# Mixture-of-experts trunk on one core: the first two units of the down stage woven over two PSUM banks

### What is the reference?

```python
def expert_ffn(xb, w_gu, b_gu, w_dn, b_dn):
    h = xb @ w_gu + b_gu
    g = jnp.minimum(h[..., 0::2], SWIGLU_LIMIT)
    up = jnp.clip(h[..., 1::2], -SWIGLU_LIMIT, SWIGLU_LIMIT)
    glu = g * jax.nn.sigmoid(SWIGLU_ALPHA * g)
    return ((up + 1.0) * glu) @ w_dn + b_dn

x = layer_norm(DEEPNORM_ALPHA * x + pool_mixer(x, pool_w, pool_scale), mix_ln_g, mix_ln_b)
# each token: its 4 experts of 32, weighted by a softmax of their logits
h = moe_ffn(x, router_w, router_b, w_gu, b_gu, w_dn, b_dn)
x = layer_norm(DEEPNORM_ALPHA * x + h, ffn_ln_g, ffn_ln_b)
```

### Which lines change?

`down` takes a tuple of units. Units 0 and 1 are passed together: both bias matmuls come first, then for each k and each pair of parts the matmul of unit 0 (into `tb[0]`) and that of unit 1 (into `tb[1]`). The waits ahead are those of the last unit, and the last matmul of the call adds to `s_down` for all of its units at once. Units 2 and 3 are still passed singly, in the order of before.

```diff
-            def down(j, n, width):
-                h, k0 = down_unit(n)
-                pe.wait_ge(s_lo, j * DN + n + 1)
+            def down(j, units, width):
+
+                pe.wait_ge(s_lo, j * DN + units[-1] + 1)
+                k0 = down_unit(units[0])[1]
                 pe.wait_ge(s_alo, j * GU + k0 + 4)
-                if n == 0:
+                if k0 == 0:
                     pe.wait_ge(s_yrow, rows_out(j))
                     pe.wait_ge(s_select, j + 1)
-                if k0 == 0:
-                    pe.matmul(tb[h], select[:, :], bias_rows[:, h * 512:(h + 1) * 512], start=True, stop=False)
+                    for n in units:
+                        h = down_unit(n)[0]
+                        pe.matmul(tb[h], select[:, :], bias_rows[:, h * 512:(h + 1) * 512], start=True, stop=False)
                 for k in range(k0, k0 + 4):
-                    end = k == KD - 1
-                    hi, lo = (w_parts[:, part, n % PARTS, k - k0] for part in range(2))
-                    pe.matmul(tb[h], act_parts[:, 0, k], hi, start=False, stop=False)
-                    pe.matmul(tb[h], act_parts[:, 0, k], lo, start=False, stop=False)
-                    last = pe.matmul(tb[h], act_parts[:, 1, k], hi, start=False, stop=end)
-                last.then_inc(s_down, 2 if n == DN - 1 and width == P else 1)
+                    for a, b in ((0, 0), (0, 1), (1, 0)):
+                        for n in units:
+                            h = down_unit(n)[0]
+                            last = pe.matmul(tb[h], act_parts[:, a, k], w_parts[:, b, n % PARTS, k - k0],
+                                             start=False, stop=k == KD - 1 and a == 1)
+                done = len(units) + (DN - 1 in units and width == P)
+                last.then_inc(s_down, done)
...
-                for n in range(DN):
-                    down(j, n, width)
-                    if n == 1:
-                        pe.wait_ge(s_out_of, out_of(j, GU - 1))
-                        turn_x(j + 1)
+                down(j, (0, 1), width)
+                pe.wait_ge(s_out_of, out_of(j, GU - 1))
+                turn_x(j + 1)
+                for n in range(2, DN):
+                    down(j, (n,), width)
```

### Where does the old version spend its time?

The page is one execution under the profiler, slowest core; times in us unless marked ns, Lnnn a source line. Parts: engine busy times, 40 slices in busy tenths (PEclk is TensorE's granted clock), DMA queues, the critical chain, the costliest instruction groups (busy, mean ns, idle before and its releaser), DMA issues.

```text
span 1655.8 us, 34016 instructions
## 1 busy us (share of the span) xinstructions
PE 1568.6 (95%) x12610; PEld 1450.8 (88%) x12610; DVE 830.9 (50%) x1674; ACT 591.2 (36%) x1044; POOL 370.2 (22%) x588
## 2 busy tenths in 40 slices
PE   6949999999999999999999999999999999999970
PEld 6839998989998899999999999999999999999970
DVE  4655444445544445554444455545555555455546
ACT  3423233333333333333333333334333433343332
POOL 1331110212221121222211212222222222222224
PEclk9979999999999999999999999999999999999995
DMA  9566877789877778988888889889999999999935
GB/s 359 219 238 231 285 257 237 281 284 336 291 271 267 269 283 300 336 300 280 279 281 277 297 301 336 297 281 317 321 319 320 319 319 319 320 318 322 325 85 203
DMA packets 230167, 475.15 MB, mean 287 GB/s; under 512 B 12032, under 2 KB 17520, under 8 KB 230144
## 3 DMA queue, kind: packets, MB, share of 16 engines
q1 hardware_dynamic: 214112, 430.90, 72.2%
q0 software_dynamic: 16032, 43.92, 10.6%
HBM read 439.27 MB, written 35.52 MB: 287 GB/s over the span
## 4 chain that ended last, share of the span: by engine, by line
PE 92%; DVE 3%; DMA 2%; ACT 1%; issue 1%; POOL 1%; SPq 0%; POOLq 0%; DVEq 0%
PE pair L536 60%; PE pair L554 7%; PE pair L553 7%; PE pair L552 7%; PE pair L567 4%; PE pair L524 2%; PE pair L548 1%; PE pair L437 1%; PE pair L510 1%; DVE fin L966 1%; PE pair L563 1%; DMA sum_rows<-y_rows 1%; ACT fin L623 1%; DMA scale_b<-mix_scale 1%; PE pair L519 0%
## 5 line engine op out<-in xcount | busy, mean ns | idle before, releaser
L536 PE MATMUL pair<-x_cols,raw 128*128 128x128 f32 (+3 forms) x8192 | 1004.0, 285 | 0.9 <-ACT x_cols L665 0.9
L536 PEld LDWEIGHTS pair<-x_cols,raw 128*128 128x128 f32 x8192 | 994.0, 196 | 10.3 <-issue 8.2
L932 DVE TENSOR_SCALAR inner<-pair,bias_cur 128x160 f32<-128x160 f32 x256 | 98.2, 384 | 623.9 <-PE pair L536 621.6
L918 DVE TENSOR_TENSOR w_parts<-raw,w_parts 128x2048 fp32r<-128x2048 f32 x128 | 292.7, 2287 | 87.9 <-ACT w_parts L711 87.9
L699 ACT ACTIVATE sig<-inner 128x160 f32<-128x160 f32 x256 | 85.8, 335 | 638.1 <-DVE inner L932 638.0
L711 ACT ACTIVATE w_parts<-raw 128x2048 fp32r<-128x2048 f32 x128 | 244.1, 1907 | 105.7 <-DMA raw<-w_dn 69.4
L552 PE MATMUL pair<-w_parts,act_parts 128*128 128x512 f32 x512 | 202.3, 395 | 0.0
L554 PE MATMUL pair<-w_parts,act_parts 128*128 128x512 f32 x512 | 200.1, 391 | 0.0
L553 PE MATMUL pair<-w_parts,act_parts 128*128 128x512 f32 x512 | 199.7, 390 | 0.0
L1090 POOL CAST select<-kc 128x128 fp32r x32 | 9.3, 289 | 705.9 <-PE pair L567 491.3
L1064 POOL DMA_INDIRECT sum_rows<-y_rows,idx_cur x66 | 105.7, 1601 | 79.4 <-ACT y_rows L678 46.0
(11 more groups left out here) (140 smaller groups left out, 934.4 us busy)
## 6 DMA issues: line engine op xcount, KB each, us to landing
raw<-w_gu SPq DMA_DIRECT2D x128, 2048.0 KB, 12.1
raw<-w_dn SPq DMA_DIRECT2D x64, 2048.0 KB, 12.6
x_t<-x SPq DMA_DIRECT2D x8, 512.0 KB, 6.3
x_rows<-x_t SPq DMA_DIRECT2D x8, 512.0 KB, 3.0
sum_rows<-y_rows SPq DMA_DIRECT2D x8, 512.0 KB, 3.4
fin<-sum_rows SPq DMA_DIRECT2D x8, 512.0 KB, 7.6
out<-fin SPq DMA_DIRECT2D x8, 512.0 KB, 2.6
gb<-ln SPq DMA_DIRECT2D x4, 512.0 KB, 11.9
```

The source lines that it names most:

```text
L536: last = pe.matmul(ub[r][:, t * SLOTS:t * SLOTS + width], w[:, k, t], x_cols[:, k, 0:width], start=t == 0 and k == 0, stop=k == KD - 1, sk ...
L918: ve.tensor_tensor(w_parts[:, 1, n % PARTS], raw[:, GU // 2 + h, k0:k0 + 4], w_parts[:, 0, n % PARTS].bitcast(F32), ALU.subtract).then_inc ...
L932: ve.tensor_scalar(g, gate, bias(u), LIMIT, ALU.add, ALU.min).then_inc(s_in, 1)
```

### How long did it take before?

| what | value |
|---|---|
| time, median of 3 runs | 1659.94 us (1659.88 to 1661.58) |
| profiled execution: its own time | 1658.09 us |
| its span, first to last instruction | 1655.8 us |
| granted TensorE clock, mean | 0.978 |
| TensorE (PE) busy | 1568.6 us, 95% |
| VectorE (DVE) / ScalarE (ACT) busy | 830.9 us, 50% / 591.2 us, 36% |
| chain that ended last | PE 92%; DVE 3%; DMA 2% |
| gate-and-up matmuls L536, share of that chain | 60% |
| down matmuls L552, L553, L554, share of that chain | 7% each |
| longest wait of PE inside the job loop | 0.9 us, once (L536 for ACT `x_cols`) |

### Did it help?

Slower: a run takes 1.5% more time than it did.

| | before | after |
|---|---|---|
| time, median | 1659.91 us (4 runs, 1658.56 to 1661.58) | 1685.16 us (4 runs, 1683.59 to 1686.46) |
| ratio to before, 95% interval | | 1.0151 [1.0139, 1.0164] |
| profiled execution: its own time / its span | 1658.09 / 1655.8 us | 1684.94 / 1682.7 us |
| granted TensorE clock, mean | 0.978 | 0.978 |

The change costs 25.25 us, 0.79 us for each of the 32 jobs. The lines of the code have moved: the three matmuls of `down` are now L555 (before L552 to L554), the bias matmuls L550, the splits L714 on ScalarE and L921 on VectorE (before L711 and L918), `down_tail` L566 and L570.

What follows compares the result with a forecast made beforehand. TensorE was taken to bound the kernel. Per job, 0.60 us of waiting, 0.04 us signal, 0.08 us restart and perhaps part of a weight load made 0.75 us; 32 jobs add 24 us: 1684 us, range 1675 to 1691 us.

Steps and rivals of the forecast that it cites:

- TensorE sets the end: Whole kernel: TensorE holds 92% of the chain of waits, so only matmul pace or TensorE waiting moves the time.
- The pace of the matmuls: Down stage: a matmul follows the last every 0.227 us, across a change of bank as inside one; weaving keeps this.
- The rival: Woven pair: alternating banks gives 0.20 us per matmul, 23 us gained, 1662 us or little under; chances faster 0.02, same 0.03.
- The slack: Split of unit 3 into unit 0's slot: signal 2.95 us later, slack 2.35 us, so TensorE waits 0.60 us per job.
- 0.04 us for the signal: From the end of VectorE's split to TensorE's unit 3: about 0.04 us added, as between ScalarE and VectorE.
- The restart: First matmul of unit 3 after the wait: 0.08 us more, read from a step of 0.31 us, not 0.23.
- room for a weight load: At unit 3's restart: part of a weight load may show too; the estimate per job was 0.75 us.
- Nothing gives the wait back: Behind the split in all 32 jobs: no slack to give back; ScalarE's later column copies still come before TensorE needs them.

### Why the prediction held

**The main cause.** The changed kernel is slower by 25 us (1685.16 against 1659.91 us) because units 0 and 1 of the down stage now end and signal together. Four units share three slots of split weights, so unit 3's weights go into the slot of unit 0: ScalarE writes their high part and then VectorE their low part once unit 0 has signalled. That slot now comes free 2.95 us later, the split is late, and TensorE starts unit 3 of every job 0.65 us late and takes 0.14 to 0.18 us more over it. It is shown from both sides: with the order of before and only the signal of unit 0 moved to the end of unit 1, the kernel took 1686.13 us (ratio 1.0154 [1.0137, 1.0171]), and with the weave and the late signal kept and only the split of unit 3 cut in two halves, so that VectorE's first half runs beside ScalarE's second, it took 1659.72 us (0.9997 [0.9988, 1.0007]).

**TensorE sets the end, so a wait in it is paid in full.** Held. There are 32 new waits of TensorE for VectorE's split, one in each job, and the 0.83 us read from one job, times 32, is 26.6 us against 25.3 us measured. From the first bias matmul of the first job to that of the last, over 31 jobs, it is 0.80 us each. The page of the profile gives an idle time of 15.7 us, 0.49 us a job, which is less than the loss: the record of the last matmul before the wait is 0.39 us long where the next could have started after 0.23 us, and the slower restart is in no idle column. Nor are the shares of the chain of the two splits, 4% and 4%, the loss; they are some 135 us, in most of which TensorE was at work on the transposes and on unit 2.

**The pace of the matmuls stays at 0.227 us, over one bank or two.** Held. The 26 matmuls of the pair take 6.00 us woven and 6.00 us one unit after the other, and 31 jobs of the woven kernel with halved splits take 1439.7 us where they took 1439.6 us before. The rival, matmuls that follow each other every 0.20 us when the banks alternate, would have given back 832 x 0.027 = 22.5 us (the prediction wrote 23), and nothing of it showed. The granted clock was 1.00, which is 2.4 GHz, in the pair's stretch of both kernels. By the Trainium skill, "TensorE: Matmul & The Clock Gate", section "Back-to-back issue gap", the gap of an isolated matmul of N columns at that clock is N / 2.4 + 2.5 ns, which is 216 ns for 512 columns as an estimate from that page. The trace has 227 ns in both orders, and the measurement decides. The sustained figure of about 131 ns for 512 columns in that section of the Trainium skill does not agree with this trace either.

**The slack: 2.35 us of time against 2.95 us of delay.** Held, and it is a threshold. The prediction let the split end 2.95 us later than before, of which 2.35 us was slack, and set 0.60 us of waiting and 0.04 us for the signal. Measured, unit 3 starts 0.65 us late. A signal of unit 0 delayed by 1.59 us in the old order cost nothing (1659.39 us, ratio 0.9998 [0.9988, 1.0008]). In the woven order, a signal 0.227 us earlier than in the changed kernel gave back 0.245 us a job in the loop, and 5.5 us of the whole time (1679.69 us).

**The restart: 0.08 us was set, 0.14 to 0.18 us measured.** This term of the sum was too small; the total of 0.75 us a job, in which 0.03 us was rounded up as room for a weight load, came near the 0.80 us of the loop, and 1684 us near 1685.16 us. The prediction read the 0.08 us from one step, the first of unit 2 after the transposes (0.31 us, not 0.23). The same trace has more: that unit takes 2.60 us from its first matmul's start to its last's (794.19 to 796.79), where unit 3, which follows without a break, takes 2.49 us (797.02 to 799.51). That is 0.11 us, without any wait for the split. With the signal alone made late, the first step after the wait is 0.33 us and unit 3 takes 2.63 us, 0.14 us more than before. The weight load of the first matmul is held by the wait too: its row in the changed kernel shows 0.91 us of idle time ended by VectorE's split. The Trainium skill, "TensorE: Matmul & The Clock Gate", section "Architectural detail: the array is 16× 32×32, not 1× 128×128", says that TensorE's queue can pull weight loads ahead of matmuls in flight. By that rule a load whose matmul waits with nothing in flight has nothing to hide behind. The trace agrees in so far as load and matmul of the restarted unit both start at 808.93. How much of the 0.14 to 0.18 us is the load was not isolated, and neither was why it is 0.18 us in the changed kernel and 0.14 us with the signal alone made late.

**Nothing gives the wait back, and nothing else is late.** Held. The copies of the next job's columns on ScalarE moved behind the later split. In the job shown they run from 806.46 to 807.80, before unit 3 starts at 808.93 and so well before the next gate-and-up matmul that reads them. The whole trace has no wait of TensorE for them beyond the single one of 0.9 us that was there before.

### What carries over to other kernels?

An instruction that signals for several units also decides when their buffers come free: before merging or weaving, take the time from the release of the slot to its next use (6.6 us here), subtract the chain that refills it (1.92 + 2.29 us of split here, and a few hundredths for the signal), and compare the slack that is left, 2.35 us, with the delay of the signal. In this kernel a delay below the slack was free (1.59 us), and what exceeded it was paid by every job, with the restart on top. If a weave must stay, the refill can be shortened by letting its two engines overlap on halves, which here took away the whole loss. The weave over two banks had no gain of its own here, so it did not make up for any part of the wait.

### What did the runs show of the hardware?

A start of TensorE that is 0.65 us late cost 0.14 to 0.18 us on top in the twelve matmuls after it, in two kernels; twelve matmuls after the transposes, without such a wait, took 0.11 us more than twelve in an unbroken row. Thirty-two such waits left the mean granted clock at 0.978. Pairs of a 128-column weight load and a 512-column matmul followed each other every 0.227 us, over one PSUM bank or alternating between two. A split of 128 x 2048 that was cut into two of 128 x 1024 took 2.36 us from start to end in place of 2.29 us on VectorE, and 2.01 us in place of 1.92 us on ScalarE.
